# An MoE decoder layer on one core: TensorE's chunk count is signalled by the last product of each chunk

## The edit

TensorE no longer waits for its own last product and then counts it with an instruction of its own. The last product of every chunk raises `s_used` (in the projections `s_proj`) itself, and the engines that waited for `s_gu`, `s_down` or `s_win` wait for the matching count of `s_used` or `s_proj`. Three semaphores go.

```diff
+        def dn_end(i0, last=False):
+
+            return dn_chunk(i0, last) + DN_CHUNKS
+
...
                 if q >= PARTS:
-                    sp.wait_ge(s_win, q - PARTS + 1)
+                    sp.wait_ge(s_proj, q - PARTS + 1)
...
                 elif c0 < PARTS:
-                    sp.wait_ge(s_win, (5, 6, 3, 4)[c0])
+                    sp.wait_ge(s_proj, (5, 6, 3, 4)[c0])
...
-            sp.wait_ge(s_down, 2 + 2 * nit)
+            sp.wait_ge(s_used, dn_end(1, True) + PER_LOOP * nit)
...
-            def result(i0, it):
+            def result(i0, it, last=False):
...
-                act.wait_ge(s_down, i0 + 1 + 2 * it)
+                act.wait_ge(s_used, dn_end(i0, last) + PER_LOOP * it)
...
-            result(1, nit)
+            result(1, nit, last=True)
...
-                dve.wait_ge(s_gu, i + 1)
+                dve.wait_ge(s_used, gu_chunk(i0) + GU_CHUNKS + PER_LOOP * it)
...
                 last.then_inc(s_proj, 1)
-                pe.wait_ge(s_proj, q + 1)
-                pe.sem_inc(s_win, 1)
...
-                    last.then_inc(s_used if k < K - 1 else s_gu, 1)
-                pe.wait_ge(s_gu, i + 1)
-                pe.sem_inc(s_used, 1)
+                    last.then_inc(s_used, 1)
...
                     if k % 2:
-                        last.then_inc(s_used if k < KF - 1 else s_down, 1)
-                pe.wait_ge(s_down, i + 1)
-                pe.sem_inc(s_used, 1)
+                        last.then_inc(s_used, 1)
```

More of the change, by code:

```diff
@@ L208, in hybrid_moe_step @@
         s_ring = [sem(f"s_ring{n}") for n in range(RING)]
-        s_win = sem("s_win")
         s_hi, s_lo = sem("s_hi"), sem("s_lo")
@@ L230, in hybrid_moe_step @@
         s_count, s_over, s_prefix = sem("s_count"), sem("s_over"), sem("s_prefix")
-        s_idx, s_sel, s_txd, s_gu, s_gs, s_free, s_act, s_hdn = (
-            sem(n) for n in ("s_idx", "s_sel", "s_txd", "s_gu", "s_gs", "s_free", "s_act", "s_hdn"))
-        s_thd, s_down, s_y = (sem(n) for n in ("s_thd", "s_down", "s_y"))
+        s_idx, s_sel, s_txd, s_gs, s_free, s_act, s_hdn = (
+            sem(n) for n in ("s_idx", "s_sel", "s_txd", "s_gs", "s_free", "s_act", "s_hdn"))
+        s_thd, s_y = (sem(n) for n in ("s_thd", "s_y"))
         s_xg = [sem(f"s_xg{i}") for i in range(2)]
```

## The program it belongs to

```python
def expert_block(args):
    xblk, e = args                                   # 128 rows of one expert
    gu = xblk @ w_gate_up[e] + b_gate_up[e]          # 1024 -> 2048
    g, up = gu[..., :D_FF], gu[..., D_FF:]
    g = jnp.minimum(g, SWIGLU_LIMIT)
    up = jnp.clip(up, -SWIGLU_LIMIT, SWIGLU_LIMIT)
    hdn = (up + 1.0) * (g * jax.nn.sigmoid(SWIGLU_ALPHA * g))
    return hdn @ w_down[e] + b_down[e]               # 1024 -> 1024
yb = lax.map(expert_block, (xb, block_e)).reshape(P, D)
```

## Where the time went without the edit

| | before |
|---|---|
| time, median of 3 runs | 1545.41 us (1545.14 to 1545.65) |
| span of the profiled execution | 1544.7 us |
| TensorE matmul busy | 1412.9 us, 91% |
| VectorE busy | 1270.9 us, 82% |
| ScalarE busy | 920.6 us, 60% |
| share of TensorE in the chain that ended last | 90% |
| products of line 1162 in that chain | 68% |
| moved by DMA | 452.73 MB, mean 293 GB/s |

### One profiled run, no edit

How to read it: one execution, slowest core, us unless ns; L and a number is a source line. 1 busy time by engine, 2 the same in 40 slices (tenths; PEclk the granted TensorE clock), 3 DMA queues, 4 the chain that set the end, 5 groups by cost and what they waited for, 6 DMA issues and landing times.

```text
span 1544.7 us, 18328 instructions
## 1 busy us (share of the span) xinstructions
PE 1412.9 (91%) x6212; PEld 1095.3 (71%) x6212; DVE 1270.9 (82%) x1012; ACT 920.6 (60%) x651; POOL 106.2 (7%) x95
## 2 busy tenths in 40 slices
PE   5999994799999999999999999999999999999960
PEld 4775452677777777777777777777777777777750
DVE  2779855778888888888888888888888888888848
ACT  3012342567766776776776776776776776777622
POOL 1000001000000000000000000000000000000000
PEclk9999996899999999999999999999999999999985
DMA  9302016578989998999998998898988899999718
GB/s 293 99 19 95 16 54 250 207 272 351 351 350 357 352 348 345 352 337 362 352 348 345 352 356 342 348 350 352 344 347 357 342 355 344 349 358 352 285 41 294
DMA packets 100783, 452.73 MB, mean 293 GB/s; under 512 B 13114, under 2 KB 25946, under 8 KB 66763
## 3 DMA queue, kind: packets, MB, share of 16 engines
q1 hardware_dynamic: 89120, 426.39, 72.5%
q0 software_dynamic: 9776, 19.70, 3.4%
q10 hardware_dynamic: 1867, 6.38, 1.1%
HBM read 446.30 MB, written 22.33 MB: 303 GB/s over the span
## 4 chain that ended last, share of the span: by engine, by line
PE 90%; issue 3%; DVE 3%; DMA 2%; ACT 1%; SPq 0%; ACTq 0%; DVEq 0%; POOLq 0%
PE ps L1162 68%; PE ps L1005 6%; PE ps L1034 5%; PE ps L1147 2%; PE ps L1172 2%; PE ps L1155 2%; DVE h L940 2%; PE ps L1191 1%; PE ps L972 1%; DMA row_bufs<-normed_rows_dram,idx_cur 1%; DMA vec_rows<-in_conv_ln_b_dram 1%; PE ps L1097 1%; PE ps L1060 1%; DVE h L930 0%; DMA ring<-choice_rows_dram 0%
## 5 line engine op out<-in xcount | busy, mean ns | idle before, releaser
L749 DVE TENSOR_TENSOR w_lo<-ring_more,w_hi 128x2048 fp32r<-128x2048 f32 x192 | 435.5, 2287 | 82.5 <-ACT w_hi L503 82.5
L749 DVE TENSOR_TENSOR w_lo<-ring,w_hi 128x2048 fp32r<-128x2048 f32 x192 | 435.6, 2286 | 70.6 <-ACT w_hi L503 70.6
L503 ACT ACTIVATE w_hi<-ring_more 128x2048 fp32r<-128x2048 f32 x192 | 366.1, 1916 | 146.1 <-PE ps L1162 119.2
L503 ACT ACTIVATE w_hi<-ring 128x2048 fp32r<-128x2048 f32 x192 | 366.4, 1917 | 133.8 <-PE ps L1162 106.2
L1162 PE MATMUL ps<-w_hi,x_hi 128*128 128x512 f32 x1024 | 279.7, 395 | 2.4 <-DVE x_lo L872 2.4
L1162 PE MATMUL ps<-w_lo,x_hi 128*128 128x512 f32 x1024 | 275.6, 391 | 0.0
L1162 PE MATMUL ps<-w_hi,x_lo 128*128 128x512 f32 x1024 | 274.7, 390 | 0.0
L1162 PEld LDWEIGHTS ps<-w_hi,x_hi 128*128 128x128 f32 x1024 | 191.0, 189 | 52.6 <-issue 11.7
L1162 PEld LDWEIGHTS ps<-w_lo,x_hi 128*128 128x128 f32 x1024 | 193.3, 189 | 40.9
L1162 PEld LDWEIGHTS ps<-w_hi,x_lo 128*128 128x128 f32 x1024 | 193.1, 189 | 40.4
L1162 PE MATMUL ps<-w_hi,h_hi 128*128 128x512 f32 x512 | 162.6, 399 | 2.1 <-DVE w_lo L749 2.1
(11 more groups left out here) (209 smaller groups left out, 973.2 us busy)
## 6 DMA issues: line engine op xcount, KB each, us to landing
ring<-in_w_gate_up_dram SPq DMA_DIRECT2D x128, 1024.0 KB, 6.7
ring_more<-in_w_gate_up_dram SPq DMA_DIRECT2D x128, 1024.0 KB, 6.7
ring<-in_w_down_dram SPq DMA_DIRECT2D x64, 1024.0 KB, 6.1
ring_more<-in_w_down_dram SPq DMA_DIRECT2D x64, 1024.0 KB, 6.0
ring<-choice_rows_dram SPq DMA_DIRECT2D x8, 1024.0 KB, 7.8
ring<-in_w_in_dram SPq DMA_DIRECT2D x12, 512.0 KB, 7.0
wout<-in_w_out_dram SPq DMA_DIRECT2D x1, 4096.0 KB, 14.9
h<-in_x_prompt_dram SPq DMA_DIRECT2D x4, 512.0 KB, 5.7
```

The source lines that it names most:

```text
L503: act.activation(out=w_hi[:, c0 % PARTS, :], in_=raw(c0), func=ACT.Copy).then_inc(s_hi, 1)
L749: dve.tensor_tensor(w_lo[:, c0 % PARTS, :], raw(c0), w_hi[:, c0 % PARTS, :].bitcast(F32), ALU.subtract).then_inc(s_lo, 1)
```

## Timing with the edit

Run time went down by 2.2%.

The changed kernel takes 1509.06 us (1507.73 to 1509.59, 4 runs) against 1545.28 us before; the ratio is 0.9775 (95% interval 0.9763 to 0.9786), 36.2 us less.

A forecast was written before the change was run, and what follows sets the result against it. The prediction took TensorE to set the pace in the expert stage, losing time at two product ends per block. Its sum was 1545.4 - 32.5 + 2 - 0.5 = 1514.4 us, say 1514, with a range of 1510 to 1523 us.

The forecast's parts named there:

- TensorE sets the pace, and each block loses time at two ends: Expert stage: transposes start 0.56 us late after gate/up, 0.49 us after down; 31 blocks give 32.5 us at most.
- A remainder of 2 us at the switch from products to transposes: Block ends in the expert stage: about 2 us of the gain taken off for switching to another kind of product.
- 0.5 us in the projections: Projections: a gain of 0.5 us, since chunks end the same way but are partly held by ScalarE.
- VectorE and the DMA engines keep up: Expert blocks of about 36.7 us: VectorE busy for some 0.90, DMA engines for 0.93, so both keep up.
- The way to the other side: Expert blocks: the weight stream gives no more than 0.90, blocks wait for weights, time stays 1545 us; chance of same 0.04.

## Looking back

### Why the prediction missed its range by 0.9 us

The main cause of the 36.2 us is the wait of TensorE for its own last product, at two places in each expert block: behind the gate/up products and behind the down products. With the wait in place the stream runs dry, and nothing of the next work, its weight load included, goes on until the product has signalled. With the waits in the blocks taken out alone the kernel took 1510.38 us against 1544.11 us, 33.7 us less; with them kept but the separate increment gone it took 1531.46 us. Groups of four products start 0.907 us apart in the stream and pairs 0.453 us apart; measured against this cadence, the wait alone makes the next work start 0.40 us late behind gate/up and 0.30 us late behind down, and the increment behind the wait adds 0.16 us to each.

The weight load shows the mechanism. In one block before, the load (PEld) and the transposes (PE) behind gate/up are:

```profile
823.02 0.85 PEld L1147 LDWEIGHTS ps<-ident,row_bufs 128*128 128x128 f32 x8 [0.79 <-issue]
823.05 1.06 PE L1147 MATMUL ps<-ident,row_bufs 128*128 128x128 f32 x8 [0.40 <-PE ps L1162]
```

and after:

```profile
841.13 1.02 PEld L1148 LDWEIGHTS ps<-ident,row_bufs 128*128 128x128 f32 x8
841.35 1.03 PE L1148 MATMUL ps<-ident,row_bufs 128*128 128x128 f32 x8
```

Before, the load starts 0.03 us ahead of the first transpose, after the wait. After, it starts 0.22 us ahead, under the last products.

Point by point:

- **TensorE sets the pace, and each block loses time at two ends: right.** The forecast took 0.56 + 0.49 = 1.05 us in a block, 32.5 us at most in 31, read from start to start against the cadence rather than from the idle column (0.40 and 0.32 us). The blocks became 1.07 us shorter, 33.2 us in 31. The idle column would have given 21.8 us. That 1.05 and 1.07 us lie so close is in part luck. The 0.49 us came from a single block; over all blocks the median is 0.46 us, so the late starts are 1.02 us in a block, 31.6 us in 31. The rest lies in something the forecast did not count, the transposes behind the wait. By the Trainium skill (Perfetto Trace Analysis, "Tensor Engine Instruction") a matmul's end in the profile is computed, and its semaphore is updated only after PSUM has acknowledged the writes and becomes visible later still. The trace agrees as to the computed end: a group's listed end lies 0.16 us behind the start of its successor (1.07 against 0.91 us), and by that much the idle column understates the gap (0.40 against 0.56 us). The two later steps cannot be told apart in these rows.
- **A remainder of 2 us at the switch from products to transposes: wrong.** This term of the sum had no row behind it. Without the wait the transposes start 0.00 and 0.01 us behind the cadence; there is no remainder. The switch even gave something back: the group behind the transposes of hidden rows started 1.02 us after them before (837.21 - 836.19) and starts 0.96 us after them now (818.33 - 817.37), and behind those of the next tokens it is 0.99 and 0.96 us, medians of the blocks. Of these 0.09 us in a block, some 0.03 us go back into the down products (11.21 us before, 11.25 us after, from their bias products to their last pair). The rows that would have said that there is no remainder were there in the kernel before, where the output projection passes into transposes without a break:

```profile
136.98 22.53 PE L1034 MATMUL ps<-wout,mixT 128*128 128x512 f32 x48 [1.80 <-issue]
159.35 0.60 PE L1015 MATMUL ps<-ident,glu_p 128*30 128x128 f32 x4
```

- **0.5 us in the projections: wrong in size.** The prediction called them partly held by ScalarE. Of the six chunk ends ScalarE held only two, the fourth (a gap of 1.46 us, which stays) and the last (1.41 us, which stays). Four were TensorE's own, and they gave 2.2 us; the projections changed alone took 2.0 us off. The timeline of that stretch would have told, and it is the same count times gap as in the blocks.
- **VectorE and the DMA engines keep up: right.** They were put at 0.90 and 0.93 of a block; they are busy for 0.90 and 0.92 of it. VectorE's waits for ScalarE's high parts shrank from 153.0 to 120.7 us over 256 waits; that slack paid for the faster pace.
- **The way to the other side (each block waits for its weights): it did not come.** No wait of ScalarE for a weight load is in the list after.

With 2 us of remainder left out and 2.2 us in place of 0.5 us, the same sum gives 1545.4 - 32.5 - 2.2 = 1510.7 us, inside the range. Of the remaining 1.6 us, 0.7 us is what the 31 blocks gave beyond 32.5 us. Another 0.3 us came from the end of the very first gate/up products, which the forecast did not count: it lies ahead of the 31 blocks, and no idle time is listed there, but the transposes behind it started 0.31 us late before and 0.01 us late after. Some 0.6 us are left that no row of the change explains; a spread of that size is seen between runs of one kernel (1507.73 to 1509.59 us).

One thing was left open in the prediction and is settled by runs: it priced each block end as a whole, the wait and the increment behind it together. They split 23.0 to 9.9 us of the blocks' 33 us, but the increment alone is free (1508.04 us with the increment and no wait, 1509.06 us with neither; 0.9770 and 0.9775 of the kernel before on the same chip). So the whole gain hangs on the wait. The Trainium skill (PSUM — Partial Sum Buffer, "Engine vs sequencer instructions") says that a semaphore increment that stands as an instruction of its own is no sign that the matmul ahead of it has completed, and that the increment belongs on the matmul. By that rule the kernel before could not just drop its wait. No run here tried an increment of its own as a completion signal.

### What to carry to other kernels

Look for an engine that waits for its own last instruction only to raise a second semaphore: let the instruction raise the count itself and let readers of the other semaphore wait for the matching count. Price such a wait from start to start against the cadence of the stream (here 0.56 us where the idle column said 0.40), times every place where nothing else holds the engine, the small stages too. Do not subtract a switch cost that no row shows; here a switch elsewhere in the same trace told.

### What the runs showed of the hardware

- A separate increment of TensorE cost 0.16 us behind a wait that had emptied its stream, and nothing without a wait ahead of it (next work 0.00 and 0.01 us behind the cadence, 1140.72 against 1140.13 us for the 31 blocks).
- The wait for its own product cost TensorE 0.40 us behind groups over four banks and 0.30 us behind pairs. Why these differ was not tried.
- Ahead of the expert stage, short stretches at the lower of TensorE's two clock levels (1.2 GHz; a granted clock of 1.00 is 2.4 GHz throughout) moved about from run to run, each time while TensorE was running products. Before, 48 output products took 22.53 us with a granted clock of 0.92 in their stretch; after, 20.84 us at 1.00:

```profile
137.00:159.00 22.00, 22.00 (x48) 9.66 (x49) 21.93 (x40) 2.05 (x2) 0.40 (x1) 0.92 0.05 20
```

```profile
131.00:152.00 21.00, 20.37 (x48) 9.15 (x49) 20.93 (x38) 2.58 (x5) 0.40 (x1) 1.00 0.08 34
```

  The kernel after lost the same 1.7 us twice further on. 32 products took 15.67 us against 13.97 us, and 16 products took 8.78 us against 7.08 us, with a clock of 0.89 and 0.81 in their stretches:

```profile
182.00:198.00 16.00, 15.76 (x35) 7.00 (x36) 4.92 (x6) 8.19 (x21) 0.00 (x0) 0.89 0.23 59
222.00:231.00 9.00, 9.00 (x22) 2.97 (x21) 5.04 (x10) 1.72 (x4) 0.00 (x0) 0.81 0.14 58
```

  The 48 products took 22.5 us in four of the seven profiles and 20.8 us in three, and this does not follow the change.
- TensorE's first instruction, which waits for a DMA, started anywhere from 13.02 to 16.35 us in the seven profiles, with the change in it or not. A difference of one to three microseconds between single profiles should be looked for there, and in the clock ahead of the expert stage, first.
